# A hybrid encoder step: squares of the last two groups are made one group ahead, and the group norm's sum, spread and scaling move up

**Profile.** One profiled execution on the slowest core, in us unless ns is written; L12 is line 12 of the kernel. 1 busy time (PEld: TensorE's weight loads), 2 busy tenths in 40 slices (PEclk: granted clock), 3 DMA queues, 4 the chain that ended last, 5 costly groups with the idle time before them and its releaser, 6 DMA issues.

```text
span 2276.9 us, 36932 instructions
## 1 busy us (share of the span) xinstructions
PE 2151.5 (94%) x14272; PEld 2066.1 (91%) x14272; DVE 1345.3 (59%) x2044; ACT 753.4 (33%) x1235; POOL 162.3 (7%) x193
## 2 busy tenths in 40 slices
PE   4999999999899999989989898999999999999997
PEld 2999999999789999979889797879999999999997
DVE  2677455555476666666776546547665665554554
ACT  4422123222344443432120524223223223233443
POOL 1000000000111111122220000000000000000110
PEclk9999999999999999999999999999999999999999
DMA  7456433332666666725323343343221222285553
GB/s 261 146 165 186 127 88 87 89 98 80 192 212 196 193 193 197 223 95 153 116 68 115 109 144 130 130 150 101 76 94 62 69 94 75 84 302 174 184 183 107
DMA packets 327520, 315.77 MB, mean 139 GB/s; under 512 B 15939, under 2 KB 284165, under 8 KB 326399
## 3 DMA queue, kind: packets, MB, share of 16 engines
q1 hardware_dynamic: 266144, 244.94, 34.8%
q10 hardware_dynamic: 53343, 41.84, 5.8%
q0 software_dynamic: 7936, 27.66, 3.3%
HBM read 235.47 MB, written 78.92 MB: 138 GB/s over the span
## 4 chain that ended last, share of the span: by engine, by line
PE 78%; DVE 9%; issue 7%; ACT 2%; DMA 2%; POOL 1%; ACTq 1%; SPq 0%; DVEq 0%; POOLq 0%
PE PS L1294 26%; PE PS L1653 18%; PE PS L1472 11%; PE PS L1691 9%; PE PS L1598 3%; PE PS L1458 3%; PE PS L1451 1%; PE PS L1379 1%; PE PS L1625 1%; DVE pool_s L2088 1%; PE PS L1439 1%; DVE ada_sum L1776 1%; DMA x<-h_s 1%; DMA bc_head<-in_d_skip 1%; POOL fx L766 0%
## 5 line engine op out<-in xcount | busy, mean ns | idle before, releaser
L1294 PE MATMUL PS<-act_a_hi,w_hi 128*128 128x368 f32 (+1 forms) x1296 | 431.9, 333 | 22.2 <-DVE acc L2117 15.5
L1294 PE MATMUL PS<-act_a_hi,w_lo 128*128 128x368 f32 (+1 forms) x1296 | 428.7, 331 | 0.0
L1294 PE MATMUL PS<-act_a_lo,w_hi 128*128 128x368 f32 (+1 forms) x1296 | 428.4, 331 | 0.0
L1719 DVE TENSOR_TENSOR w_lo<-w_raw,w_hi 128x1024 fp32r<-128x1024 f32 x94 | 120.4, 1280 | 269.5 <-ACT w_hi L783 269.1
L1294 PEld LDWEIGHTS PS<-act_a_hi,w_hi 128*128 128x128 f32 x1296 | 247.3, 191 | 31.3 <-issue 23.9
L1294 PEld LDWEIGHTS PS<-act_a_lo,w_hi 128*128 128x128 f32 x1296 | 247.4, 191 | 0.0
L1294 PEld LDWEIGHTS PS<-act_a_hi,w_lo 128*128 128x128 f32 x1296 | 247.2, 191 | 0.0
L1472 PE MATMUL PS<-act_a_hi,w_hi 128*128 128x368 f32 (+1 forms) x576 | 194.6, 338 | 3.8 <-ACTq L956 3.8
L1472 PE MATMUL PS<-act_a_lo,w_hi 128*128 128x368 f32 (+1 forms) x576 | 190.6, 331 | 0.0
L1472 PE MATMUL PS<-act_a_hi,w_lo 128*128 128x368 f32 (+1 forms) x576 | 190.2, 330 | 0.0
L1653 PE MATMUL PS<-act_b_hi,blk_hi 128*128 128x272 f32 x640 | 184.9, 289 | 2.1 <-DVE g_val L2239 2.1
(11 more groups left out here) (311 smaller groups left out, 4493.7 us busy)
## 6 DMA issues: line engine op xcount, KB each, us to landing
w_raw<-in_w_in SPq DMA_DIRECT2D x64, 512.0 KB, 5.1
acs_in<-acs_c SPq DMA_DIRECT2D x36, 512.0 KB, 5.7
w_raw<-in_w_ffn_down SPq DMA_DIRECT2D x34, 512.0 KB, 4.1
ada<-in_w_ada SPq DMA_DIRECT2D x16, 1024.0 KB, 5.4
d_raw<-in_w_ffn_down SPq DMA_DIRECT2D x32, 512.0 KB, 4.1
gp_s<-gp ACTq DMA_DIRECT2D x24, 544.0 KB, 4.1
f_s<-g_val POOLq DMA_DIRECT2D x22, 544.0 KB, 3.6
pair_raw<-in_w_ffn_gate SPq DMA_DIRECT2D x10, 1024.0 KB, 6.8
```

Of the source, the lines that this page charges most:

```text
L1294: e = pe.matmul(PS[:, n, 0:w], wt[a], at_[b][:, o:o + w], start=(k == 0 and q == 0), stop=(k == len(steps) - 1 and q == 2))
L1719: dve.tensor_tensor(w_split[v][1][:, :], w_raw[v][:, :], w_split[v][0][:, :].bitcast(F32), ALU.subtract)\
```

**Starting point.**

- Median of 3 runs: 2274.27 us (2273.26 to 2278.41)
- Profiled execution: 2278.57 us, span 2276.9 us
- TensorE busy: 2151.5 us (94%)
- VectorE busy: 1345.3 us (59%)
- ScalarE busy: 753.4 us (33%)
- GpSimd busy: 162.3 us (7%)
- Products of branch B's projection: about 1021 to 1255 us of the span

**Computes.**

```python
y = y.reshape(b, L, D_INNER) * jax.nn.silu(z)
yg = y.reshape(b, L, N_SSM_GROUPS, D_INNER // N_SSM_GROUPS)          # 4 groups of 512 channels
yg = yg * lax.rsqrt(jnp.mean(yg * yg, axis=-1, keepdims=True) + EPS)
b_out = yg.reshape(b, L, D_INNER) * norm_w
merged = sigmoid(g_a) * (a_out @ w_branch_a) + sigmoid(g_b) * (b_out @ w_branch_b)
# branch A, computed beside it: for each of 4 channel groups, the mean over a window of 2, 4, 8 or 16 tokens
# minus the token itself, before a linear map
```

**Change tried.** For groups 2 and 3 the load, the squares (ScalarE) and their addition (GpSimd) are issued one group earlier, behind the other work of that group. In groups 1 and 2 the sum over channels comes after the first piece and no longer after the third, the spread after the second and no longer after the fourth, the variance at the first and no longer at the third, and the scaling at the third and fifth and no longer at the fifth and sixth. Group 0 keeps its places.

```diff
@@ SyncE
             for g in range(GROUPS):
-                if g < GROUPS - 1:
-                    y_again(g + 1)
+                if g == 0:
+                    y_again(1)
+                if g < GROUPS - 2:
+                    y_again(g + 2)
                 for q in range(4):
@@ GpSimd
             for g in range(GROUPS):
-                if g < GROUPS - 1:
-                    square_sums(g + 1)
+                if g == 0:
+                    square_sums(1)
                 pool_out(2 * g)
                 pool_in(2 * g + 1)
                 if g < GROUPS - 1:
                     tokens_rms(g + 1)
                 pool_out(2 * g + 1)
                 if g < GROUPS - 1:
                     pool_in(2 * g + 2)
+                if g < GROUPS - 2:
+                    square_sums(g + 2)
@@ ScalarE
                     hi(U_B + 4 * g + q + 1, 1 - q % 2, "brb", 6 * (4 * g + q))
-                    if g < GROUPS - 1:
+                    if g < GROUPS - 1 and (q or g == 0):
                         group_norm(g + 1, q)
+                    if g < GROUPS - 2 and q == 3:
+                        group_norm(g + 2, 0)
@@ TensorE
-                        if q == 1 and m == 0 and g < GROUPS - 1:
+                        if q == (g == 0) and m == 0 and g < GROUPS - 1:
                             group_sum(g + 1)
-                    if q == 1 and g < GROUPS - 1:
+                    if q == (g == 0) and g < GROUPS - 1:
                         spread_rms(g + 1)
@@ VectorE
                         if piece in (0, 3):
                             window_sums(2 * g + piece // 3)
                         if piece in (1, 4):
                             means(2 * g + piece // 4)
-                        if g < GROUPS - 1 and piece == 2:
+                        if g < GROUPS - 1 and piece == (0 if g else 2):
                             group_variance(g + 1)
-                        if g < GROUPS - 1 and 4 <= piece < 6:
-                            for f in ((0, 1, 2), (3,))[piece - 4]:
+                        if g < GROUPS - 1:
+                            for f in ({2: (0, 1, 2), 4: (3,)} if g else {4: (0, 1, 2), 5: (3,)}).get(piece, ()):
                                 y_norm(g + 1, f)
```

**Predicted.** TensorE sets the pace in the branch-B products, idling only where VectorE spends over 6.15 us on a piece; -9.8, -1.4 and +14.2 us sum to +3.0, giving 2277.5 us, range 2271 to 2284.

**After the run.** The edit hardly moved the run time (+0.23%).

The changed kernel takes 2281.2 us (median of 10 runs, 2278.41 to 2286.74) against 2276.21 us before (10 runs beside it): a ratio of 1.0023, 95% interval 1.0015 to 1.0031. That is 5.0 us longer. The time lies 3.7 us above the forecast of 2277.5 us and inside the range that was given. TensorE's busy time did not grow (2150.0 us after, 2151.5 before, 14272 matmuls in both), so in sum the added time is time in which TensorE stands.

A forecast was written before the change was run, and what follows sets the result against it.

The forecast's parts named there:

- The wait: Groups 1 and 2, after the second piece: TensorE's spreading product stands about 7.1 us for GpSimd's power, +14.2 us.
- The gain: First pieces of groups 1 and 2: collision idling goes, -9.8 us; at their fifth pieces about 0.7 us each, -1.4.
- What the sum lacked: Branch-B products: -9.8 and -1.4 us of idling regained against +14.2 us of new waits, +3.0 us in all.
- once per group: Branch-B pieces: the slowed piece after a gap, 7.74 us against 6.15, stays once per group.
- the way to a slower end: Last two pieces: moved additions collide with subtractions and bank additions; with a pooling-load delay, some 3 us each, 2283 us.
- The other half of that way: First pooling load: delayed by the earlier load of group 2, some 3 us.

**Why the prediction was right, and which terms were mis-sized.**

**What sets the outcome.** The change takes one collision away in each of groups 1 and 2 and puts one wait into each, and the wait is dearer. The wait is the main cause of the slower end: TensorE's spread of the group norm's factors now stands after the second piece of a group, and the power that it spreads stands in GpSimd's list behind the store of that same piece's means. TensorE stood 7.1 us for it in group 1 and as long in group 2, 14.2 us together, and ran the spread behind it at the low clock, another 4.0 us. With the power alone moved ahead of those stores and loads, the changed kernel fell from 2281.2 to 2262.6 us.

**The wait, term by term: right.** It was forecast from 2.4 us of means, 4.4 us of issues and power and 0.3 us of hand-overs, 7.1 us twice, and 7.1 us twice was measured. It could be read off because the order in one engine's list and the durations were both known.

**The gain: right in its cause and in the idling, with the clock left out.** The forecast was that VectorE's small copies at the first piece of groups 1 and 2 (3.75 and 2.4 us for 15 elements) waited out GpSimd's additions of squares, and that TensorE would regain 11.2 us of idling. The copies took 0.16 to 0.18 us once the additions were elsewhere, and TensorE's waits for bank additions fell from 15.5 to 4.6 us, by 10.9. With only the squares made a group ahead the kernel took 2263.81 us, 0.9942 of the kernel before: about 13 us. That is more than the idling, since three of the four pieces that had taken 7.4 to 7.7 us also went back to 6.1; the fourth still took 7.67.

The Trainium skill, in "SBUF — State Buffer", section "SBUF: two separate sides", says that VectorE and GpSimd share a pair of memory ports under an exclusive lock, held for a whole instruction. The traces agree: before the change, the first slow copy ended at 1089.12 us and the first addition of squares at 1089.08, the second slow copy at 1091.74 and the second addition at 1091.71. After it, two of VectorE's subtractions with two operands in SBUF took 7.16 us beside the additions. VectorE's bank additions, with one operand in PSUM, took 0.53 us beside an addition that was running.

**What the sum lacked.** It gave +3.0 us (14.2 - 11.2); the stage grew by 6.5 and the median by 5.0. (Of the 3.7 us between the forecast time and the measured one, 1.9 lie in the starting point: three runs of the kernel before had given 2274.27 us, the ten beside the change gave 2276.21.) Three terms were missing or mis-sized:

- The spread after a long stand runs at the low clock: granted 0.50 and 0.60, 4.40 and 3.85 us in the two groups against 2.15 us before, +4.0. The prediction put it at nothing: it spoke of the low clock only as a slowed piece "once per group".
- The slowed pieces were taken as unchanged, one per group. Before, there were two in each of groups 1 and 2, one behind the gap and one behind the sum over channels, of 7.4 to 7.7 us; after, there were two in group 2 and none in group 1, -2.9. No run shows what decides which pieces are slowed.
- One collision came back. The moved additions ran beside two of VectorE's low parts in group 1, the next bank additions came late, and TensorE stood 2.3 us at the first piece of group 2, with a piece of 7.74 us behind it. The prediction named this only as the way to a slower end. The other half of that way, a delay of the first pooling load by the earlier load of group 2, did not come: VectorE waited 2.4 us for that load before and 2.5 after. With GpSimd held back until the low parts were done, the changed kernel took 2277.75 us, 0.9999 of the kernel before, and the gap was gone.

Together: 14.2 - 10.9 + 4.0 - 2.9 + 2.3 = +6.7, against the 6.5 us measured in the stage. The missing terms partly cancel, so it is in part luck that the sum came out this close. That the wait and the gain were foreseen with their causes is not luck.

**What stays open.** Squares ahead with the old places of sum, spread and scaling reached 0.9942, and squares ahead with the new places and the power first 0.9936; the intervals overlap (0.9922 to 0.9963 and 0.9918 to 0.9955). So nothing here shows that moving sum, spread and scaling up is worth anything by itself. The second of those kernels still held the 2.3 us collision; the two repairs were not tried together.

**What to carry to other kernels.**

When a product is moved up in one engine's list, walk back through the list of every engine that feeds it: what comes ahead of the feeding instruction there, and which data does that wait for? Here a 2.2 us power had its input at 1089.66 us and began at 1098.46, because it stood behind a store of the very piece that TensorE had just finished. And when work is moved off a collision, look at what the other engine does at the new place: both pairs of additions that were moved met VectorE's low parts, and one of them held VectorE up.

**What the runs showed of the hardware.**

- In these traces a gap of the same length did not always cost the clock. Before the first piece of group 2 TensorE stood 2.26 us in the changed kernel and 2.26 us in the one with the power first. In the changed kernel the piece behind it took 7.74 us, in the other 6.16. The second is the profiled execution alone, at 2258.98 us the fastest of that kernel's four (median 2262.6); whether the piece was slowed in the others is not shown. The rows (span, TensorE busy, weight loads, VectorE, ScalarE, GpSimd, granted clock, DMA), first of the changed kernel, then of the kernel with the power first:

```profile
1143.70:1151.50 7.80, 7.77 (x39) 7.80 (x39) 4.00 (x5) 0.00 (x0) 1.84 (x1) 0.78 0.20 67
```

```profile
1127.60:1133.70 6.10, 6.10 (x38) 6.10 (x39) 3.88 (x5) 0.00 (x0) 1.81 (x1) 1.00 0.25 86
```

- A piece was also slowed with no gap ahead of it. In the kernel with only the squares made a group ahead, TensorE ran five pieces and the sum over channels without a break, the sum at a granted clock of 1.00, and the piece behind it took 7.67 us at 0.78. The sum is 18 matmuls of one column each. The chain there:

```profile
1117.95 30.18 PE PS L1300 x180
1148.14 1.89 PE PS L1496 x18
1150.02 7.67 PE PS L1300 x36
```

- In a collision either engine may be the one that is held. At 1074 us in the changed kernel VectorE's two low parts took the usual 2.48 us, and GpSimd's two additions took 10.27 us instead of 7.49 (a later subtraction of VectorE's ran beside them too, 1.65 us instead of 1.22). At 1136 us VectorE's pair took 7.16 us and GpSimd's additions 8.69. VectorE had begun first in both, by 0.45 and by 0.84 us; what decides which engine is held is not shown:

```profile
1074.67 10.27 POOL L671 TENSOR_TENSOR ysq<-ysq 128x2176 f32<-128x2176 f32 x2 [9.21 <-ACT ysq L991]
...
1074.22 2.48 DVE L1989 TENSOR_TENSOR act_a_lo<-y_in,act_a_hi 128x1088 fp32r<-128x1088 f32 x2
```
